# Attention keys of two heads multiplied in one stationary operand, the second head's keys kept in SBUF

### Which function is being tuned?

```python
def _mla(c_q, c_kv, k_r, positions, g_cq, w_uq, g_ckv, w_uk, w_uv):
    c_q = _rmsnorm(c_q, g_cq)
    q = (c_q @ w_uq).reshape(b, s, MLA_HEADS, QK_NOPE + QK_ROPE)      # 1024 rows, 8 heads, 64 + 32
    c_kv = _rmsnorm(c_kv, g_ckv)                                      # 1024 x 128
    k_nope = (c_kv @ w_uk).reshape(b, s, MLA_HEADS, QK_NOPE)          # w_uk is 128 x 512
    v = (c_kv @ w_uv).reshape(b, s, MLA_HEADS, V_HEAD)
    ...
    # per block of 128 query rows: scores, block-causal mask, softmax, times v
    ...
```

### What was edited?

For heads 2, 4 and 6 the key job uses 128 stationary columns, its own 64 and the next head's 64. ACT copies PSUM partitions 0 to 63 to `k_hi`, as before, and then partitions 64 to 127 to a new SBUF buffer `k_odd`. Heads 3, 5 and 7 have no key jobs on PE: ACT rounds `k_odd` to `k_hi` and DVE subtracts from it for `k_lo`, at the places in the order where they read PSUM before. `k_odd` shares its address with a raw weight buffer, so the load of the first gMLP slice moves behind the last `k_lo`. Heads 0 and 1 stay as they were. The counts of jobs and loads in the waits follow.

```diff
@@ -153,10 +153,11 @@
         c_hi = at("c_hi", 108, [P, 3, T], F32R)
         c_lo = at("c_lo", 120, [P, 3, T], F32R)
 
-        h_raw = at("h_raw", 200, [P, 320], F32)
-        h_hi = [at(f"h_hi{i}", 201.5 + 3 * i, [P, 320], F32R) for i in range(2)]
-        h_lo = [at(f"h_lo{i}", 203 + 3 * i, [P, 320], F32R) for i in range(2)]
+        h_raw = at("h_raw", 200, [P, 384], F32)
+        h_hi = [at(f"h_hi{i}", 201.5 + 3 * i, [P, 384], F32R) for i in range(2)]
+        h_lo = [at(f"h_lo{i}", 203 + 3 * i, [P, 384], F32R) for i in range(2)]
         wv_raw = at("wv_raw", 12, [P, HEADS * VH], F32)
+        k_odd = at("k_odd", 12, [P, T], F32)
         wv_hi = at("wv_hi", 28, [P, HEADS * VH], F32R)
         wv_lo = at("wv_lo", 30, [P, HEADS * VH], F32R)
 
@@ -448,6 +449,32 @@
         def job_bank(h, j):
 
             return 7 if h else (1, 0, 1, 3)[j]
+
+        def key_columns(h):
+
+            return 64 if h < 2 else 0 if h % 2 else 128
+
+        def jobs_through(h):
+
+            return sum(4 if key_columns(g) else 2 for g in range(h + 1))
+
+        def job_at(h, j):
+
+            return jobs_through(h - 1) + (j + 1 if key_columns(h) else j // 2 + 1)
+
+        def head_loads(h):
+
+            return sum(64 if key_columns(g) else 48 for g in range(h + 1))
+
+        def keys_at(h, c):
+
+            if h < 2:
+                return 2 * h + c + 1
+            return 4 + 6 * (h // 2 - 1) + (5 + c if h % 2 else 2 * c + 1)
+
+        def copied(h, c):
+
+            return keys_at(h - 1, c) + 1
 
         def v_tiles_after(jj):
 
@@ -484,13 +511,15 @@
                     sp.dma_start(q[:, :, 0:96], w_uq[:, :, c:c + 96]).then_inc(f, 16)
                     sp.dma_start(q[:, :, 96:112], w_uq[:, :, c + 80:c + 96]).then_inc(f, 16)
                     sp.dma_start(q[:, :, 112:128], w_uq[:, :, c + 64:c + 80]).then_inc(f, 16)
-                    sp.dma_start(h_raw[:, 256:320], a["w_uk"][0][:, h * 64:h * 64 + 64]).then_inc(f, 16)
-                    if h == 1 and "U" in on:
-                        load_units(sp, NZ, NZ + 1)
+                    kc = key_columns(h)
+                    if kc:
+                        sp.dma_start(h_raw[:, 256:256 + kc], a["w_uk"][0][:, h * 64:h * 64 + kc]).then_inc(f, 16)
             if "U" in on:
+                sp.wait_ge(sem("kv_lo_ready"), 2 * HEADS)
+                load_units(sp, NZ, NZ + 1)
                 sp.wait_ge(sem("v_split"), HEADS)
                 load_units(sp, NZ + 1, NZ + 3)
-                sp.wait_ge(sem("job_done"), 4 * HEADS)
+                sp.wait_ge(sem("job_done"), jobs_through(HEADS - 1))
                 sp.dma_start(ln_g[:, :], a["sgu_gain"].to_broadcast([P, SGU])).then_inc(sem("ln_full"), 16)
                 sp.wait_ge(sem("q_lo_ready"), 2 * HEADS)
                 sp.dma_start(ln_b[:, :], a["sgu_bias"].to_broadcast([P, SGU])).then_inc(sem("ln_full"), 16)
@@ -692,8 +721,12 @@
                         pe.wait_ge(sem("v_odd"), NT // 2)
                     elif j == 1:
                         pe.wait_ge(sem("q_tmp_ready"), 2 * h + j // 2 + 1)
+                    elif j == 0 and key_columns(h - 1) == 0:
+                        pe.wait_ge(sem("o_ready"), 2 * h - 3)
                     elif j == 0 or h < 2 and j == 2:
                         pe.wait_ge(sem("kv_lo_ready"), 2 * h + j // 2)
+                        if key_columns(h - 1) == 128:
+                            pe.wait_ge(sem("keys_copied"), copied(h, 1))
                     else:
                         pe.wait_ge(sem("o_ready"), 2 * (h - 1) + j // 3)
                     cs = slice((j // 2) * HALF, (j // 2 + 1) * HALF)
@@ -702,7 +735,8 @@
                             mm = mm3(pe, ps[:, b, :], (hh[:, k * P:(k + 1) * P], hl[:, k * P:(k + 1) * P]),
                                      (c_hi[:, 1 + k, cs], c_lo[:, 1 + k, cs]), k == 0, k == 1)
                     else:
-                        mm = mm3(pe, ps[0:NOPE, b, :], (hh[:, 256:320], hl[:, 256:320]),
+                        kc = key_columns(h)
+                        mm = mm3(pe, ps[0:kc, b, :], (hh[:, 256:256 + kc], hl[:, 256:256 + kc]),
                                  (c_hi[:, 0, cs], c_lo[:, 0, cs]), True, True)
                     mm.then_inc(sem("job_done"), 1)
 
@@ -750,7 +784,11 @@
                     if g % 2 == 0 and h + 1 < HEADS:
                         pe.wait_ge(sem("q_tmp_ready"), 2 * h + 4)
                     elif g % 2 and h + 2 < HEADS:
-                        pe.wait_ge(sem("kv_lo_ready"), 2 * h + 5)
+                        if key_columns(h + 2):
+                            pe.wait_ge(sem("kv_lo_ready"), 2 * h + 5)
+                            pe.wait_ge(sem("keys_copied"), copied(h + 3, 0))
+                        else:
+                            pe.wait_ge(sem("q_tmp_ready"), 2 * h + 5)
                     else:
                         pe.wait_ge(sem("o_ready"), g)
                         pe.wait_ge(sem("kv_lo_ready"), 2 * HEADS)
@@ -817,7 +855,7 @@
                             scores(s + 9)
                         elif n in (0, 1, 3):
                             scores(s + 3 + 2 * OF[n][0])
-                        if n in (0, 1, 4, 7) and ahead:
+                        if n in (0, 1, 4, 7) and ahead and (n in (0, 4) or key_columns(h + 1)):
                             job(h + 1, (0, 1, 4, 7).index(n))
                 values(NC * HEADS - 2)
                 values(NC * HEADS - 1)
@@ -1176,13 +1214,21 @@
                     c_high(2, c)
             if "A" in on:
                 def job_high(h, j):
-                    act.wait_ge(sem("job_done"), 4 * h + j + 1)
                     cs = slice((j // 2) * HALF, (j // 2 + 1) * HALF)
+                    if j in (1, 3) and key_columns(h) == 0:
+                        act.wait_ge(sem("keys_copied"), copied(h, j // 2))
+                        act.wait_ge(sem("s_done"), NT * (h - 1))
+                        act.activation(k_hi[h % 2][0:64, cs], k_odd[0:64, cs], ACT.Copy).then_inc(sem("keys_copied"), 1)
+                        return
+                    act.wait_ge(sem("job_done"), job_at(h, j))
                     if j in (0, 2):
                         act.wait_ge(sem("q_tmp_ready"), 2 * h + j // 2 + 1)
                         act.activation(q_hi[h % 2][:, cs], q_tmp[:, :], ACT.Copy).then_inc(sem("q_hi_ready"), 1)
                     else:
-                        act.activation(k_hi[h % 2][0:64, cs], ps[0:64, job_bank(h, j), :], ACT.Copy).then_inc(sem("kv_hi_ready"), 1)
+                        act.activation(k_hi[h % 2][0:64, cs], ps[0:64, job_bank(h, j), :], ACT.Copy).then_inc(sem("keys_copied"), 1)
+                        if key_columns(h) == 128:
+                            act.wait_ge(sem("kv_lo_ready"), 2 * h - 1 + j // 2)
+                            act.activation(k_odd[0:64, cs], ps[64:128, job_bank(h, j), :], ACT.Copy).then_inc(sem("keys_copied"), 1)
 
                 def outputs(g):
 
@@ -1553,14 +1599,18 @@
                 c_low(2, 1)
             if "A" in on:
                 def job_read(h, j):
-                    dve.wait_ge(sem("job_done"), 4 * h + j + 1)
                     cs = slice((j // 2) * HALF, (j // 2 + 1) * HALF)
+                    if j in (1, 3) and key_columns(h) == 0:
+                        dve.wait_ge(sem("keys_copied"), keys_at(h, j // 2))
+                        dve.tensor_tensor(k_lo[h % 2][0:64, cs], k_odd[0:64, cs], k_hi[h % 2][0:64, cs].bitcast(F32), ALU.subtract).then_inc(sem("kv_lo_ready"), 1)
+                        return
+                    dve.wait_ge(sem("job_done"), job_at(h, j))
                     if j in (0, 2):
                         if h or j:
                             dve.wait_ge(sem("q_lo_ready"), 2 * h + j // 2)
                         dve.tensor_tensor(q_tmp[:, :], ps[:, job_bank(h, j), :], tab_q[:, cs], ALU.mult).then_inc(sem("q_tmp_ready"), 1)
                     else:
-                        dve.wait_ge(sem("kv_hi_ready"), 2 * h + j // 2 + 1)
+                        dve.wait_ge(sem("keys_copied"), keys_at(h, j // 2))
                         dve.tensor_tensor(k_lo[h % 2][0:64, cs], ps[0:64, job_bank(h, j), :], k_hi[h % 2][0:64, cs].bitcast(F32), ALU.subtract).then_inc(sem("kv_lo_ready"), 1)
 
                 def row_max(s):
@@ -2012,11 +2062,12 @@
                 split_units(pool, 1, NZ)
             if "A" in on:
                 def head_split(h):
-                    pool.wait_ge(sem("hraw_full"), 64 * (h + 1))
+                    w = 256 + key_columns(h)
+                    pool.wait_ge(sem("hraw_full"), head_loads(h))
                     if h >= 2:
-                        pool.wait_ge(sem("job_done"), 4 * (h - 1))
-                    pool_link(pool, pool.tensor_copy(h_hi[h % 2][:, :], h_raw[:, :]))
-                    pool.tensor_tensor(h_lo[h % 2][:, :], h_raw[:, :], h_hi[h % 2][:, :].bitcast(F32),
+                        pool.wait_ge(sem("job_done"), jobs_through(h - 2))
```

(2 more changed lines are left out.)

### What does the profiler show before the change?

The page is one execution under the profiler, slowest core; times in us unless marked ns, Lnnn a source line. Parts: engine busy times, 40 slices in busy tenths (PEclk is TensorE's granted clock), DMA queues, the critical chain, the costliest instruction groups (busy, mean ns, idle before and its releaser), DMA issues.

```text
span 1129.2 us, 16015 instructions
## 1 busy us (share of the span) xinstructions
PE 1083.7 (96%) x5521; PEld 897.5 (79%) x5521; DVE 712.6 (63%) x927; ACT 562.6 (50%) x742; POOL 379.3 (34%) x270
## 2 busy tenths in 40 slices
PE   4999999999999999999999999979999999999997
PEld 3888888878888888888888888767888888877862
DVE  7867887873166521222223655579999999988855
ACT  6347776762264100000003322248888888878843
POOL 1413222215224223233230000115666666655510
PEclk9999999999999999999999999989999999999999
DMA  8100000113004121121213352679999999999838
GB/s 260 37 8 9 7 11 9 39 38 92 21 1 105 36 56 43 51 56 38 58 10 108 129 183 78 217 255 367 393 383 373 369 358 351 343 360 371 319 113 356
DMA packets 108857, 181.08 MB, mean 160 GB/s; under 512 B 32384, under 2 KB 69760, under 8 KB 108800
## 3 DMA queue, kind: packets, MB, share of 16 engines
q1 hardware_dynamic: 98432, 163.51, 42.2%
q0 software_dynamic: 10368, 16.80, 4.0%
HBM read 174.50 MB, written 26.74 MB: 178 GB/s over the span
## 4 chain that ended last, share of the span: by engine, by line
PE 80%; DVE 7%; SPq 4%; DMA 4%; ACT 3%; issue 3%; POOLq 0%; ACTq 0%; DVEq 0%
PE ps L405 22%; PE ps L407 22%; PE ps L406 22%; SPq L542 3%; PE ps L779 3%; PE ps L741 2%; PE ps L1023 2%; DMA raw_e<-in_w_exp_up_dram 2%; PE ps L1115 2%; DMA xre<-in_x_dram 1%; DVE negm L1570 1%; DVE we_lo L1913 1%; PE ps L1077 1%; DVE pt_lo L1603 1%; PE ps L952 1%
## 5 line engine op out<-in xcount | busy, mean ns | idle before, releaser
L1913 DVE TENSOR_TENSOR we_lo<-raw_e,we_hi 128x2048 fp32r<-128x2048 f32 x105 | 239.9, 2286 | 33.4 <-ACT we_hi L1369 27.8
L1369 ACT ACTIVATE we_hi<-raw_e 128x2048 fp32r<-128x2048 f32 x105 | 200.7, 1913 | 14.7 <-DMA raw_e<-in_w_exp_up_dram 7.0
L405 PE MATMUL ps<-ht_hi,w_hi 128*128 128x512 f32 x416 | 163.3, 393 | 0.8 <-DVE ht_lo L1484 0.4
L407 PE MATMUL ps<-ht_hi,w_lo 128*128 128x512 f32 x416 | 162.0, 389 | 0.0
L406 PE MATMUL ps<-ht_lo,w_hi 128*128 128x512 f32 x416 | 162.0, 389 | 0.0
L399 POOL CAST w_hi<-raw 128x1024 fp32r<-128x1024 f32 x34 | 37.8, 1110 | 267.0 <-PE ps L407 202.2
L1737 DVE TENSOR_TENSOR mix<-ps,mix 128x512 f32<-128x512 f32 x16 | 11.1, 691 | 173.6 <-PE ps L407 173.6
L405 PE MATMUL ps<-we_hi,xst_hi 128*128 128x512 f32 x280 | 115.8, 414 | 0.4 <-DVE xst_lo L1917 0.4
L407 PE MATMUL ps<-we_hi,xst_lo 128*128 128x512 f32 x280 | 110.4, 394 | 0.0
L406 PE MATMUL ps<-we_lo,xst_hi 128*128 128x512 f32 x280 | 109.2, 390 | 0.0
L405 PEld LDWEIGHTS ps<-ht_hi,w_hi 128*128 128x128 f32 x416 | 78.1, 188 | 17.0 <-issue 1.4
(11 more groups left out here) (328 smaller groups left out, 2505.2 us busy)
## 6 DMA issues: line engine op xcount, KB each, us to landing
raw_e<-in_w_exp_gate_dram SPq DMA_DIRECT2D x70, 512.0 KB
raw_e<-in_w_exp_up_dram SPq DMA_DIRECT2D x70, 512.0 KB
raw_e<-in_w_exp_down_dram SPq DMA_DIRECT2D x70, 512.0 KB
raw<-in_w_in_dram SPq DMA_DIRECT2D x27, 512.0 KB
yin<-y_dram SPq DMA_DIRECT2D x16, 512.0 KB, 10.1
xin<-in_x_dram SPq DMA_DIRECT2D x8, 512.0 KB, 8.0
xre<-in_x_dram SPq DMA_DIRECT2D x8, 512.0 KB, 5.9
h_dram<-h SPq DMA_DIRECT2D x8, 512.0 KB, 3.0
```

Of the source, the lines that this page charges most:

```text
L405: pe.matmul(dst, st[0], mv[0], start=first, stop=False)
L407: return pe.matmul(dst, st[1], mv[0], start=False, stop=last)
L1369: act.activation(we_hi[c % 4][:, :], raw_e[c % NS][:, :], ACT.Copy).then_inc(sem("w_hi_ready"), 1)
L1913: dve.tensor_tensor(we_lo[c % NS][:, :], raw_e[c % NS][:, :], we_hi[c % 4][:, :].bitcast(F32), ALU.subtract).then_inc(sem("w_lo_ready"), 1)
```

### How long did it take before?

| what | value |
| --- | --- |
| time, median of 3 (range) | 1129.29 us (1127.62 to 1129.82) |
| profiled execution: time / span | 1130.99 us / 1129.2 us |
| mean granted TensorE clock | 0.992 of full speed; 1.00 from 60 to 247 us |
| busy, share of the span | PE 96%, DVE 63%, ACT 50%, POOL 34% |
| first gMLP weight slice (`wu_hi`, `wu_lo`): load issued / split by POOL / first used by PE | with head 1's weights / 229.27 to 232.78 us / 253.6 us |
| last `k_lo` of attention begins | 231.9 us |

### What happened to the run time?

The edit hardly moved the run time (+0.20%).

The changed kernel took 1131.73 us (median of 9 runs, 1130.65 to 1134.38) beside 1129.82 us before (9 runs, 1127.62 to 1133.03). The ratio is 1.0020, 95% interval 1.0011 to 1.0030, so the change costs 2.3 us, 1.2 to 3.4 us by the interval (the two medians alone differ by 1.9 us).

What follows compares the result with a forecast made beforehand. The prediction took TensorE to set attention's pace, closely followed by VectorE. Removed key jobs gave -2.1 and -1.0 us, added copies +0.6 us: -2.5 us in sum, 1126.8 us, range 1124.8 to 1129.6 us.

Steps and rivals of the forecast that it cites:

- The copies were charged 0.6 us: Attention, heads where PE leads: six added ACT copies, about 0.59 us each, cost 0.1 us each, 0.6 us in all.
- way to the other side: Attention: copies delay rounding by full length while DVE holds the pace; 3.5 us on, under 1 gone, about 1132 us; slower 0.09.
- The removed matmuls were credited 3.1 us: Attention, key jobs of heads 3, 5 and 7: removing them saves 2.1 us (second-half) and 1.0 us (first-half).
- second-half jobs: Odd heads' jobs at n = 7 of the even head before, chain through PE alone: nearly the whole 2.1 us saved.
- first-half jobs: Odd heads' jobs at n = 1, shortly before or inside a stretch chained through DVE: half counted, 1.0 us saved.
- 18 x 0.23 = 4.1 us: Key jobs of heads 3, 5 and 7: 18 matmuls at 0.23 us in the chain, at most 4.1 us can go.
- TensorE sets the pace: Attention: PE busy 19.91 of 20 us, closely followed by DVE at 16.02, ACT at 14.13.
- The wide jobs were said to take the same time: Key jobs of heads 2, 4 and 6: widened, they stream the same 512 columns, so no added time.
- The later load of the first gMLP slice: Before the gMLP: load issued near 232 us, split takes 3.5 us, PE wants it at 253.6 us, so no cost.

### Why was the prediction wrong?

The prediction was 1126.8 us, a gain of 2.5 us; the kernel became 2.3 us slower (ratio 1.0020, interval 1.0011 to 1.0030). In what follows a period is the time of one head in attention, some 21 us. Periods alternate: one holds the wide key jobs and the copies, the next holds no key jobs since the change.

The main cause is the six copies of the odd heads' keys from PSUM to SBUF on ACT. Left out alone, they give back 3.0 us of the 3.1 us by which attention grew (the stretch from first score matmul to first gMLP matmul was 171.7 us before, 174.8 us after and 171.8 us without them), and the same 3.0 us with the removed matmuls put back. With zero keys in both, so that the values are the same, leaving them out moved the ratio from 0.9991 to 0.9970, 2.4 us (intervals 0.9981 to 1.0000 and 0.9960 to 0.9981).

- **The copies were charged 0.6 us, they cost 3.0 us.** This is the step that failed most: 0.1 us was charged for each of the six, because ACT has some 30% idle time in which 0.59 us should mostly find room. But ACT takes its instructions in order, and each copy stood straight behind `k_hi` and before an exponent or a rounding that DVE and then PE needed. In the changed kernel the exponent starts 1.24 us after `k_hi` starts, before it was 0.55 us. The idle time lies further on, where ACT waits for PE, and a delay made earlier isn't taken back there. Each copy cost 0.5 of its 0.59 us. With the second copy of each period moved one step of the head later, behind the next rounding, it cost 0.05 us at most, so the place in the order is what costs; the first one, moved likewise, still cost 0.6 us, because by the program PE then waits for the PSUM bank that it reads (read from the program and the times, not tried alone). The prediction described this outcome as its way to the other side (3.5 us on, under 1 us gone, about 1132 us; measured 3.0 and 0.5 in attention, 1131.73 us in all) and gave being slower a chance of only 0.09.
- **The removed matmuls were credited 3.1 us, they are worth 0.5 us.** The prediction took nearly all of the second-half jobs (key columns of rows 512 to 1023) and half of the first-half jobs as lying on the path. The arithmetic of 18 x 0.23 = 4.1 us as an upper bound holds, the share on the path was wrong. Putting them back lengthened the stretch by 0.5 us, with the copies (175.3 against 174.8 us) and without (172.3 against 171.8 us). The first-half jobs stood where the chain had no PE at all for 10 us (131.72 to 141.85 us of the trace before, ACT and DVE alone); I saw DVE in that stretch and still counted half. The second-half jobs stood on the chain, as forecast, but taking them away gave little: PE comes sooner to transposes whose bank isn't free, and ACT's rounding and DVE's `pt_lo` enter the chain in their place:

```profile
146.55 0.48 PE ps L775 x4
147.05 0.61 ACT pt_hi L1249
147.68 0.70 DVE pt_lo L1653
...
148.43 0.55 PE ps L775 x3
```

  That is the chain after the change; before, this part was PE alone. The period went from 21.37 to 21.19 us with 1.38 us of PE work gone.
- **"TensorE sets the pace" was read from a mean.** Before the change PE was busy 21.00 us in both kinds of period (21.09 and 21.37 us long), but in the one with the removed jobs the chain spends 10 us between ACT and DVE, and the busy share doesn't show it. The wide jobs and the copies fell into the other kind, whose chain was PE alone. The saving and the cost landed in different periods.
- **The wide jobs were said to take the same time.** What is left of the change without the copies and without the savings costs 0.6 us in the stretch; both wide jobs of the period whose chains were compared are 0.05 us longer, which makes 0.3 us if the other four are alike. The other half stays open.
- **The later load of the first gMLP slice costs nothing**, as forecast: POOL finished the split at 244.1 us (it began `wu_lo` at 241.68 us and took 2.39 us), and PE wanted it at 257.3 us.

The sum by what the runs showed is 3.0 - 0.5 + 0.6 = 3.1 us for attention. Each term is a difference of single traces to 0.1 us; equal work in attention gave 174.8 us twice. The time shows 2.3 us, with an interval (1.2 to 3.4 us) that holds the 3.1.

What stays open: which link of the alternation between ACT and DVE would have to become shorter for the removed matmuls to count, what the other 0.3 us of the wide jobs' period are, and where zero keys save their 3 us.

### What carries over to other kernels?

An added instruction on an engine with idle time can cost nearly its full length (here 0.5 of 0.59 us) when it stands before something that the pacing engine waits for; look at what follows it in order, not at the engine's share. Before counting a saving, follow the chain of waits through the very stretch where the work is taken away, over two periods if they alternate: a stretch in which the engine isn't in the chain gives nothing, and one in which it is gives only up to the next engine's chain. Moving the added work later helps where nothing waits for its input buffer: of the two copies of a period, moved one step later, one became nearly free (0.05 us at most) and the other held a PSUM bank that PE wanted next and cost 0.6 us, no less than before, so that 0.9 of 3.0 us came back.

### What did the runs show of the hardware?

DVE's `k_lo` took longer once both inputs lay in SBUF, but only at one of its two places. The timeline of DVE after the change:

```profile
136.67 1.13 DVE L1605 TENSOR_TENSOR k_lo<-k_odd,k_hi 64x512 fp32r<-64x512 f32 x1
148.65 0.68 DVE L1605 TENSOR_TENSOR k_lo<-k_odd,k_hi 64x512 fp32r<-64x512 f32 x1 [0.27 <-ACT k_hi L1221]
```

and that of POOL:

```profile
135.97 1.28 POOL L2091 TENSOR_TENSOR q_lo<-q_tmp,q_hi 128x512 fp32r<-128x512 f32 x1
144.98 1.28 POOL L2091 TENSOR_TENSOR q_lo<-q_tmp,q_hi 128x512 fp32r<-128x512 f32 x1 [7.73 <-ACT q_hi L1226]
```

At 148.65 us POOL is idle (its last instruction before ends at 147.80 us) and the subtraction takes 0.68 us, as it does with one input in PSUM (682 ns). At 136.67 us POOL is inside a subtraction of its own, until 137.25 us, and DVE's takes 1.13 us. The Trainium skill ("SBUF — State Buffer", section "SBUF: two separate sides") says that a DVE operation with two SBUF inputs and a GpSimd operation that reads SBUF exclude each other for the whole instruction. The trace agrees roughly: the wait until 137.25 us is 0.58 us, the excess over 0.68 us is 0.45 us. With the subtraction cut to one column the same showed again. It took 0.15 us with POOL idle, and 0.61 us where it began at 134.97 us beside this subtraction of POOL:

```profile
134.27 1.30 POOL L2092 TENSOR_TENSOR q_lo<-q_tmp,q_hi 128x512 fp32r<-128x512 f32 x1
```

It ended at 135.58 us, as POOL's did at 135.57 us. The wait stands in the trace as a longer DVE instruction and not as idle time. It cost the kernel little, for DVE's next instruction waits for ACT there even so.
